# A decoder trunk's prefix brought in two column parts, with gates and two key/value tiles run on the front part first

## The chip, the cores and the metric

One Trainium2 chip, all 8 of its cores in one launch, with no exchange between them. The time is the device time of the slowest core, in microseconds (us). The kernel before takes 600.99 us, the median of 3 runs (599.97 to 601.49).

## The reference

One layer of a hybrid decoder, for a prompt of 1024 tokens and for 8 samples of 4 new tokens each. The model width is 1024.

```python
shift1, scale1, gate1, shift2, scale2, gate2 = adaln_terms(c, p['w_ada'], p['b_ada'])
h = rms_norm(x, p['g_pre_mix']) * (1.0 + scale1) + shift1
z = jnp.einsum('btd,de->bte', h, p['w_in'])
mq, mk, mv, mo, mif, dq, dk, dv, gm, gd = split_columns(z)
```

The two mixers (an mLSTM with input and forget gates from `mif`, and differential attention) read their keys and values (`mk`, `mv`, `dk`, `dv`; 4 heads x 128 each) for the whole prefix. Then come a merge, an output projection, and an MLP with a short convolution. All is float32.

## The kernel before

Each core owns 128 prompt tokens and one sample. It computes the keys and values of the whole prefix itself: 1024 prompt columns and 4 sample columns, XW = 1028, with features on the 128 partitions. The model width is KT = 8 feature tiles, so `x`, `h_hi` and `h_lo` are 128 x 8 x 1028.

**Two halves.** The products over the prefix are made of fp32r matmuls. h is split into `h_hi` (rounded) and `h_lo` (the rest), and a weight tile into `w_hi` and `w_lo`. One key/value tile is, for each k of 8, three pairs of halves (hi hi, hi lo, lo hi) on three column pieces, cut at CUTS = 0, 344, 688, 1028: 9 matmuls. The gate product "if" has both weight halves side by side in one tile (`wif_halves`), so 6 matmuls. `of_prefix` (L512 to L518) issues them. There are 16 key/value tiles, two to a weight chunk of 1 MB.

**Weights.** SyncE (SP) issues every chunk in the order of the list CHUNKS, into four slots of `w_raw`; a chunk waits until the one four places ahead has been used (L354 to L363). The first entries are modulation chunk 0, key/value chunk 0, and modulation chunks 1 to 7. Ahead of all this SP issues the prefix x in four transfers of two feature tiles each (L346), and the small vectors (L347).

**The prologue.** ScalarE squares each feature tile of x and VectorE adds pairs. TensorE sums over the partitions with a matrix of 1/1024 ("rs", L487), and ScalarE turns the sums into `rstd` with Ln and Exp (`norm`, L983, L985). For modulation, `ada_rows` makes 32 small matmuls (L432), ScalarE copies the row (L1006), `ada_turn` turns it into columns (L441), and VectorE adds the bias (`ada_cols`, L1254, L1256). For each k, VectorE scales x in place (L1293: a piece of 4 sample columns and two of 512), ScalarE adds the shift and rounds to `h_hi` (L1016), and VectorE makes `h_lo` for the sample columns and the first 512 (L1284). For k = 1 to 6 GpSimd makes `h_lo` of the last 512 columns (L399) from a full h that ScalarE writes for it (L1019). GpSimd also makes `w_lo` of tiles 0 and 1 (L392).

**TensorE's order** (L536 to L583): modulation steps 0 and 1; then for each k the gate product and key/value tile 0, with the modulation steps that come between them; then key/value tiles 1 to 15, each over all k. ScalarE copies the gate rows out of PSUM (L1031 to L1034) and the tiles (L1050), and splits weights two tiles ahead (L999). VectorE computes the gate sequence (cumulative sums and maxima on 4 partitions, L1311 to L1340), and the low weight halves (L1278).

Each engine runs its own instructions strictly in the written order. Steps are counted on one semaphore for each engine (`T`, `A`, `G`, `V` for TensorE, ScalarE, GpSimd, VectorE), and a wait names the step that it needs.

## Time and profile before

| what | value |
|---|---|
| median time of 3 runs | 600.99 us |
| profiled execution: span of its slowest core | 583.1 us |
| spans of the eight cores | 575.3 to 583.1 us |
| TensorE busy in the span | 540.6 us (93%) |
| VectorE, ScalarE, GpSimd busy | 311.9, 158.2, 22.9 us |
| bytes moved by DMA | 101.10 MB, mean 173 GB/s |

The span runs from the first to the last instruction of a core. A run's time holds the span and what lies around it. The profiled execution has no separate time of its own beside its span, so the difference between 600.99 and 583.1 stands for what lies around it. All times within the execution count from the start of the span, and are of core 0, the slowest, unless another core is named.

### The profile page before, as it was taken

Reading aid. Unit: us, or ns where it says so; the run is one execution under the profiler, and the core shown is the slowest. Engines: PE = TensorE matmul, PEld = TensorE weight load, DVE = VectorE, ACT = ScalarE, POOL = GpSimd, SP = SyncE. Lnnn points to the kernel's source line nnn. Section 1 sums busy time; section 2 is a strip of 40 time slices with the busy share of each in tenths; the row PEclk is TensorE's granted clock in tenths of the full one; section 3 lists DMA queues with packets and bytes.
Section 4 is the critical chain, followed back from the end, with each engine's and each line's share of the span. In section 5 each row is a group of like instructions: output and inputs, shape, how many; then the busy total and the mean of one; then the engine's idle time right before and its main releaser. Section 6 shows DMA issues by size and latency. Waiting matters only on the chain.

```text
span 583.1 us, 11327 instructions; the slowest of 8 cores (575.3 to 583.1 us)
## 1 busy us (share of the span) xinstructions
PE 540.6 (93%) x4240; PEld 521.9 (90%) x4240; DVE 311.9 (53%) x692; ACT 158.2 (27%) x402; POOL 22.9 (4%) x23
## 2 busy tenths in 40 slices
PE   1669999999999999999999989999998999999994
PEld 0458899999999999999889888998997999999994
DVE  1379669377775567721879487565404444443003
ACT  3556641121111122015251324124325311111002
POOL 0043200000000000004000000000000000000000
PEclk9968999999999999998999899699997999999998
DMA  8969710405160642629621122023679888888871
GB/s 232 314 223 332 245 46 28 145 2 173 45 217 17 202 133 85 210 84 298 207 74 73 72 74 74 6 101 123 210 251 328 294 289 289 289 289 289 289 249 38
DMA packets 15188, 101.10 MB, mean 173 GB/s; under 512 B 1924, under 2 KB 2056, under 8 KB 3488
## 3 DMA queue, kind: packets, MB, share of 16 engines
q1 hardware_dynamic: 14400, 98.23, 50.4%
q0 software_dynamic: 720, 2.14, 1.2%
q8 instruction: 35, 0.57, 0.4%
q14 instruction: 17, 0.14, 0.1%
q10 hardware_dynamic: 16, 0.02, 0.0%
HBM read 98.70 MB, written 1.68 MB: 172 GB/s over the span
## 4 chain that ended last, share of the span: by engine, by line
PE 80%; DVE 7%; DMA 4%; issue 4%; ACT 3%; POOL 1%; DVEq 0%; SPq 0%; ACTq 0%; POOLq 0%
PE ps L516 31%; PE ps L417 25%; PE ps L950 7%; DMA x<-x_prefix 3%; PE ps L665 2%; PE ps L453 2%; PE ps L618 2%; DVE x L1293 2%; DVE s_t_sum L1445 1%; PE ps L872 1%; PE ps L921 1%; PE ps L722 1%; PE ps L532 1%; PE ps L432 1%; DMA w_raw<-weights 1%
## 5 line engine op out<-in xcount | busy, mean ns | idle before, releaser
L516 PE MATMUL ps<-h_hi,w_hi 128*128 128x344 f32 (+1 forms) x384 | 83.6, 326 | 0.4 <-ACT g_i L1034 0.4
L516 PE MATMUL ps<-h_lo,w_hi 128*128 128x344 f32 (+1 forms) x384 | 81.5, 320 | 0.0
L516 PE MATMUL ps<-h_hi,w_lo 128*128 128x344 f32 (+1 forms) x384 | 81.1, 319 | 0.0
L417 PE MATMUL ps<-h,w_raw 128*128 128x134 f32 x640 | 73.6, 277 | 0.0
L417 PEld LDWEIGHTS ps<-h,w_raw 128*128 128x128 f32 x640 | 73.5, 189 | 0.0
L1269 DVE SCALAR_TENSOR_TENSOR v_d<-w_raw,vec,v_d 128x256 f32<-128x256 f32 x168 | 67.6, 477 | 0.1
L516 PEld LDWEIGHTS ps<-h_lo,w_hi 128*128 128x128 f32 x384 | 64.7, 189 | 0.0
L516 PEld LDWEIGHTS ps<-h_hi,w_lo 128*128 128x128 f32 x384 | 64.4, 189 | 0.0
L516 PEld LDWEIGHTS ps<-h_hi,w_hi 128*128 128x128 f32 x384 | 63.5, 189 | 0.9 <-issue 0.8
L417 PE MATMUL ps<-ho,w_raw 128*128 128x134 f32 x448 | 60.4, 299 | 0.0
L417 PEld LDWEIGHTS ps<-ho,w_raw 128*128 128x128 f32 x448 | 58.6, 209 | 0.6 <-issue 0.4
L1254 DVE TENSOR_SCALAR ada<-ps,vec 128x2 f32<-128x2 f32 x32 | 8.0, 275 | 61.9 <-PE ps L453 51.4
L950 PE MATMUL ps<-g_ff,w_raw 128*128 128x134 f32 x352 | 40.4, 277 | 0.0
L950 PEld LDWEIGHTS ps<-g_ff,w_raw 128*128 128x128 f32 x352 | 40.3, 190 | 0.0
L1050 ACT ACTIVATE vt<-ps 128x344 f32<-128x344 f32 (+1 forms) x24 | 9.2, 456 | 87.3 <-PE ps L516 87.3
L487 PE MATMUL ps<-sq,ones_d 128*128 128x344 f32 (+1 forms) x24 | 10.6, 602 | 15.3 <-DVE sq L1228 15.3
L1204 ACT ACTIVATE a_ext<-ps 128x134 f32<-128x134 f32 x22 | 6.2, 281 | 65.0 <-PE ps L417 60.0
L1591 DVE TENSOR_SCALAR a_ext<-a_ext,vec 128x2 f32<-128x2 f32 x22 | 5.0, 228 | 34.5 <-ACT a_ext L1204 32.2
L487 PEld LDWEIGHTS ps<-sq,ones_d 128*128 128x128 f32 x24 | 5.9, 258 | 19.4 <-issue 18.6
L1609 DVE TENSOR_SCALAR y<-ps,ada 128x4 f32<-128x4 f32 (+1 forms) x16 | 3.2, 279 | 36.6 <-ACT sq_y L1212 36.6
L1293 DVE SCALAR_TENSOR_TENSOR x<-x,ada,rstd 128x512 f32<-128x512 f32 (+1 forms) x24 | 20.3, 895 | 1.1 <-issue 0.2
L1278 DVE TENSOR_TENSOR w_lo<-w_raw,w_hi 128x1024 fp32r<-128x1024 f32 x14 | 17.0, 1216 | 5.4 <-ACT w_hi L999 5.4
(263 smaller groups left out, 746.9 us busy)
## 6 DMA issues: line engine op xcount, KB each, us to landing
w_raw<-weights SPq DMA_DIRECT2D x87, 1024.0 KB, 6.8
x<-x_prefix SPq DMA_DIRECT2D x4, 1028.0 KB, 13.3
cst<-consts SPq DMA_DIRECT2D x1, 586.0 KB, 13.1
xo<-x_own SPq DMA_DIRECT2D x1, 536.0 KB, 14.9
y<-y SPq DMA_DIRECT2D x2, 268.0 KB, 2.1
state<-state_C POOLq DMA_DIRECT2D x1, 512.0 KB
C_prompt<-C_out SPq DMA_DIRECT2D x1, 258.0 KB, 6.9
C_sample<-C_outs SPq DMA_DIRECT2D x1, 258.0 KB, 7.0
```

The lines of the kernel that those rows point to most:

```text
L417: mm = pe.matmul(out, w[:, k, :], rhs[:, k, :], start=(k == 0), stop=(k == kt - 1), skip_group_check=True)
L453: mm = pe.matmul(out[:, P + 2 * t + cond:P + 2 * t + cond + 1], ada_part[:, cond, t, :], ones[:, 0:1], start=True, stop=True)
L487: mm = pe.matmul(bank("rs", i)[:, 0:CUTS[i + 1] - CUTS[i]], ones_d[:], sq[:, 2 * (pair % 2), CUTS[i]:CUTS[i + 1]], start=(pair == 0), stop ...
L516: mm = pe.matmul(bank(*name, i)[:, 0:CUTS[i + 1] - CUTS[i]], w[:, k, :], xh[:, k, CUTS[i]:CUTS[i + 1]], start=first, stop=last)
L618: mm = pe.matmul(out[:, (t - t0) * NQ:(t - t0 + 1) * NQ], kt_m[:, h, t * P:(t + 1) * P], q_m[:, h, Q0:OWN], start=True, stop=True)
L665: mm = pe.matmul(out[:, 0:DH + 1], wk[:, t, :], v_m[:, t, h, :], start=(t == 0), stop=(t == NKT - 1))
L950: mm = pe.matmul(outs[j // 3][:, j % 3 * OWN:(j % 3 + 1) * OWN], w[:, t, j, :], g_ff[:, f, :], start=(f == 0 and j % 3 == 0), stop=(f == F ...
L1050: act.activation(dst[:, CUTS[i]:CUTS[i] + n], out[:, 0:n], ACT.Copy, scale=scale).then_inc(*A.step("kv" if i < 2 else "kt", j, i))
L1254: dve.tensor_scalar(ada[:, p_ * KT + k, :], out[:, P + 2 * t:P + 2 * t + 2], bias, vec[:, v:v + 1], ALU.add, ALU.mult).then_inc(*V.step(*n ...
L1269: dve.scalar_tensor_tensor(out=ada_part[:, cond], in0=w[:, :, k, :], scalar=c_t[:, k, cond:cond + 1], in1=ada_part[:, cond], op0=ALU.mult, ...
L1278: dve.tensor_tensor(w_lo[:, j % 2], tiles2(slot_of(chunk_at("kv", j // 2)))[:, j % 2], w_hi[:, j % 2].bitcast(F32), ALU.subtract).then_inc ...
L1293: dve.scalar_tensor_tensor(out=x[:, k, cols], in0=x[:, k, cols], scalar=col(SCALE1, k, cond), in1=rstd[:, cols], op0=ALU.mult, op1=ALU.mul ...
```

## The change

The prefix columns are cut at 688. The front 688 columns of x come first, in four transfers, behind the small vectors; the back 340 (with the sample's 4) come after modulation chunk 7. Key/value chunk 0 gets a buffer of its own, in memory of `vt` that is used only later, so the four slots hold modulation chunks from the start. The mean square is taken for the front alone (ScalarE squares one tile of a pair, VectorE the other), and later for the back alone. TensorE runs the gate product and key/value tiles 0 and 1 over the front columns for each k, with turn k+1 and rows k+2 of the modulation in between. Then it takes the back's mean square, and then the same three products over the back columns for each k. GpSimd keeps only the low half of the gate weights. VectorE makes all of `h_lo` and the low halves of tiles 0 and 1. The lambda terms move ahead of the squares. ScalarE copies results out between the back tiles.

```diff
+FRONT = CUTS[2]
+FRONT_CUTS = ((0, slice(0, CUTS[1])), (0, slice(CUTS[1], FRONT)))
+BACK_CUTS = ((1, slice(SEQ, XW)), (0, slice(FRONT, SEQ)))
...
+APART = CHUNKS.index(("kv", 0))
...
+    w_first = nc.alloc_sbuf_tensor_at("w_first", [P, CW], F32, offset=vt_at)
+    w_hi2 = nc.alloc_sbuf_tensor_at("w_hi2", [P, KT, P], F32R, offset=vt_at)
+    w_lo2 = nc.alloc_sbuf_tensor_at("w_lo2", [P, KT, P], F32R, offset=vt_at + KT * P * 4)
...
+    def turn_of(c):
+        return c - (c > APART)
+
     def slot_of(c):
-        return w_raw[:, c % SLOTS, :]
+        return w_first[:] if c == APART else w_raw[:, turn_of(c) % SLOTS, :]
...
+            sp.dma_start(vec[:], d_vec).then_inc(vec_loaded, 16)
             for i in range(4):
-                sp.dma_start(x[:, 2 * i:2 * i + 2, :], d_x[:, 2 * i:2 * i + 2, :]).then_inc(x_loaded[i], 16)
-            sp.dma_start(vec[:], d_vec).then_inc(vec_loaded, 16)
+                sp.dma_start(x[:, 2 * i:2 * i + 2, 0:FRONT], d_x[:, 2 * i:2 * i + 2, 0:FRONT]).then_inc(x_loaded[i], 16)
+            in_slots = []
             for c, name in enumerate(CHUNKS):
                 if c == 1:
                     sp.dma_start(wif[:], d_wif).then_inc(wif_loaded, 16)
                 if name == ("kv", 1):
+                    for i in range(4):
+                        sp.dma_start(x[:, 2 * i:2 * i + 2, FRONT:XW], d_x[:, 2 * i:2 * i + 2, FRONT:XW]).then_inc(x_loaded[4 + i], 16)
+                if name == ("kv", 2):
                     sp.dma_start(cst[:], d_cst).then_inc(cst_loaded, 16)
                     sp.dma_start(xo[:], d_xo).then_inc(xo_loaded, 16)
-                if c >= SLOTS:
-                    old = CHUNKS[c - SLOTS]
+                if c == APART:
+                    sp.dma_start(slot_of(c), d_w[c]).then_inc(first_loaded, 16)
+                    continue
+                if len(in_slots) >= SLOTS:
+                    before_c = in_slots[-SLOTS]
+                    old = CHUNKS[before_c]
                     if old in ADA_BEHIND.values():
                         sp.wait_ge(*V.after("ada_sum", *old[1:]))
-                    elif old == ("kv", 0):
-                        sp.wait_ge(*G.after("w_lo", 1))
                     elif old[0] == "kv":
                         sp.wait_ge(*V.after("w_lo", 2 * old[1] + 1))
                     else:
-                        sp.wait_ge(*T.after("used", c - SLOTS))
-                sp.dma_start(slot_of(c), d_w[c]).then_inc(w_loaded[c % SLOTS], 16)
+                        sp.wait_ge(*T.after("used", before_c))
+                in_slots.append(c)
+                sp.dma_start(slot_of(c), d_w[c]).then_inc(w_loaded[turn_of(c) % SLOTS], 16)
...
-            ada_rows(SCALE1, 1)
-            take_banks("if", banks=(0, 1, 2))
-            take_banks("kv", 0, banks=(3, 4, 5))
+            for i in range(2):
+                product("if", i, banks=(i,))
+                product("kv", 0, i, banks=(2 + i,))
+                product("kv", 1, i, banks=(4 + i,))
+            pe.wait_ge(*freed("if", 0))
+            pe.wait_ge(*freed("if", 1))
+            pe.wait_ge(*freed("kv", 0, 0))
             pe.wait_ge(*G.after("wif_lo"))
             for k in range(KT):
-                if 1 <= k < KT - 3:
-                    ada_rows(SCALE1, k + 3)
-                pe.wait_ge(*V.after("h_lo", k))
+                pe.wait_ge(*V.after("h_lo", k, 0))
+                of_prefix(("if",), ((wif_halves, h_hi), (wif_halves, h_lo)), k, (0, 1))
                 if 0 < k < KT - 1:
-                    pe.wait_ge(*G.after("h_lo", k))
-                of_prefix(("if",), ((wif_halves, h_hi), (wif_halves, h_lo)), k)
+                    ada_turn(SCALE1, k + 1)
+                if k == 0:
+                    pe.wait_ge(*V.after("w_lo", 0))
+                of_prefix(("kv", 0), key_pairs(0), k, (0, 1))
+                if k == 0:
+                    ada_rows(SCALE1, 1)
+                    pe.wait_ge(*V.after("w_lo", 1))
+                of_prefix(("kv", 1), key_pairs(1), k, (0, 1))
                 if k == 0:
                     ada_turn(SCALE1, 1)
-                    ada_rows(SCALE1, 2)
-                    pe.wait_ge(*G.after("w_lo", 0))
-                of_prefix(("kv", 0), key_pairs(0), k)
-                if k == 0:
-                    ada_turn(SCALE1, 2)
-                    ada_rows(SCALE1, 3)
-                if k + 3 < KT:
-                    ada_turn(SCALE1, k + 3)
-            for j in range(1, KV_TILES):
-                if j == 1:
-                    pe.wait_ge(*G.after("w_lo", j))
-                else:
-                    pe.wait_ge(*V.after("w_lo", j))
-
-                take_banks("kv", j, banks=(6, 7, bank_of["if", 0]) if j == 1 else ((3, 4, 5), (0, 1, 2))[j % 2])
+                if k + 2 < KT:
+                    ada_rows(SCALE1, k + 2)
+
+            product("rs", 2, banks=(6,))
+            pe.wait_ge(*freed("rs", 2))
+            for pair in range(KT // 2):
+                pe.wait_ge(*V.after("sq_sum", pair, 2))
+                mm = pe.matmul(bank("rs", 2)[:, 0:XW - FRONT], ones_d[:], sq[:, 2 * (pair % 2), 0:XW - FRONT],
+                               start=(pair == 0), stop=(pair == KT // 2 - 1))
+                mm.then_inc(*T.step("sq_used", KT // 2 + pair))
+            T.also("rs", 2)
...
+            for k in range(KT):
+                pe.wait_ge(*V.after("h_lo", k, 1))
+                of_prefix(("if",), ((wif_halves, h_hi), (wif_halves, h_lo)), k, (2,))
+                for j in range(2):
+                    of_prefix(("kv", j), key_pairs(j), k, (2,))
...
+            act.wait_ge(*T.after("lam"))
+            act.activation(lam[:, 2:4], bank("lam")[:, 0:2], ACT.Exp).then_inc(*A.step("lam"))
+            for pair in range(KT // 2):
+                act.wait_ge(x_loaded[pair], 16)
+                if pair >= 2:
+                    act.wait_ge(*T.after("sq_used", pair - 2))
+                act.activation(sq[:, 2 * (pair % 2), :], x[:, 2 * pair, 0:FRONT], ACT.Square).then_inc(*A.step("sq", pair))
...
+            def high(k, cuts):
+                for cond, cols in cuts:
                     act.wait_ge(*V.after("h", k, cols.start))
                     act.activation(h_hi[:, k, cols], x[:, k, cols], ACT.Identity, bias=shift(k, cond)).then_inc(*A.step("h_hi", k, cols.start))
-                if 0 < k < KT - 1:
-                    act.wait_ge(*A.after("h_hi", k, cols.start))
-                    act.activation(x[:, k, cols], x[:, k, cols], ACT.Identity, bias=shift(k, cond)).then_inc(*A.step("h_full", k))
+
+            def square_back(pair):
+                act.wait_ge(x_loaded[KT // 2 + pair], 16)
+                act.wait_ge(*T.after("sq_used", KT // 2 + pair - 2))
+                for i in range(2):
+                    act.activation(sq[:, 2 * (pair % 2) + i, 0:XW - FRONT], x[:, 2 * pair + i, FRONT:XW], ACT.Square).then_inc(*A.step("sq_back", pair, i))
+
+            for k in range(KT):
+                high(k, FRONT_CUTS)
                 if k == 0:
+                    split(0)
                     split(1)
-                    ada_to_row(SCALE1, 1)
-                if k + 2 < KT:
-                    ada_to_row(SCALE1, k + 2)
-
-            for i in range(3):
+                if k + 1 < KT:
+                    ada_to_row(SCALE1, k + 1)
+                if k == KT - 2:
+                    square_back(0)
+            for pair in range(1, KT // 2):
+                square_back(pair)
+            norm(rstd[:, FRONT:XW], "rs", 2)
...
+            keys_values(0, (0,))
+            for k in range(KT):
+                high(k, BACK_CUTS)
+                if k == 1:
+                    keys_values(0, (1,))
+                if k in (2, 3):
+                    keys_values(1, (k - 2,))
+                if k == 5:
+                    split(2)
+                if k in (4, 6):
+                    gates_out(k // 2 - 2)
+            gates_out(2)
+            keys_values(0, (2,))
+            keys_values(1, (2,))
+            split(3)
...
+            def h_of(k, cuts, back):
+                for cond, cols in cuts:
+                    dve.scalar_tensor_tensor(out=x[:, k, cols], in0=x[:, k, cols], scalar=col(SCALE1, k, cond), in1=rstd[:, cols], op0=ALU.mult, op1=ALU.mult).then_inc(*V.step("h", k, cols.start))
+                for cond, cols in cuts:
                     dve.wait_ge(*A.after("h_hi", k, cols.start))
-                    dve.scalar_tensor_tensor(out=h_lo[:, k, cols], in0=x[:, k, cols], scalar=col(SHIFT1, k, cond), in1=h_hi[:, k, cols].bitcast(F32), op0=ALU.add, op1=ALU.subtract).then_inc(*V.step("h_lo", k))
-
+                    dve.scalar_tensor_tensor(out=h_lo[:, k, cols], in0=x[:, k, cols], scalar=col(SHIFT1, k, cond), in1=h_hi[:, k, cols].bitcast(F32), op0=ALU.add, op1=ALU.subtract).then_inc(*V.step("h_lo", k, back))
+
+            def squares_back(pair):
+                buf = 2 * (pair % 2)
+                dve.wait_ge(*A.after("sq_back", pair, 1))
+                cols = slice(0, XW - FRONT)
+                dve.tensor_tensor(sq[:, buf, cols], sq[:, buf, cols], sq[:, buf + 1, cols], ALU.add).then_inc(*V.step("sq_sum", pair, 2))
 
             dve.wait_ge(*V.after("b1", SCALE2))
+            ada_cols(SCALE1, 0)
+            dve.wait_ge(*A.after("rstd", "rs", 1))
+            for k in range(KT):
+                if k:
+                    ada_cols(SCALE1, k)
+                dve.wait_ge(*V.after("ada", SCALE1, k))
+                h_of(k, FRONT_CUTS, 0)
+                if k == 0:
+                    split(0)
+                    split(1)
+                if k == KT - 2:
+                    squares_back(0)
+            for pair in range(1, KT // 2):
+                squares_back(pair)
             dve.wait_ge(*A.after("rstd", "rs", 2))
             for k in range(KT):
-                ada_cols(SCALE1, k)
-                dve.wait_ge(*V.after("ada", SCALE1, k))
-                for cond, cols in H_CUTS:
-                    dve.scalar_tensor_tensor(out=x[:, k, cols], in0=x[:, k, cols], scalar=col(SCALE1, k, cond), in1=rstd[:, cols], op0=ALU.mult, op1=ALU.mult).then_inc(*V.step("h", k, cols.start))
-                h_low(k)
-            dve.wait_ge(*V.after("h_lo", KT - 1))
-            dve.wait_ge(*G.after("h_lo", KT - 2))
+                h_of(k, BACK_CUTS, 1)
+            split(2)
...
```

## Rows read from the trace of the kernel before

**Rows 1.** The page: the span, and section 1, busy us (share) xinstructions.

```profile
span 583.1 us, 11327 instructions; the slowest of 8 cores (575.3 to 583.1 us)
...
PE 540.6 (93%) x4240; PEld 521.9 (90%) x4240; DVE 311.9 (53%) x692; ACT 158.2 (27%) x402; POOL 22.9 (4%) x23
```

**Rows 2.** Chain of waits, 0 to 130 us: start, us, what held it.

```profile
2.49 18.50 DMA x<-x_prefix
...
28.66 1.29 DVE lam L1240
...
38.38 5.94 DMA w_raw<-weights
...
69.43 39.83 PE ps L516 x252
```

**Rows 3.** Timeline of PE: start, us, line, operation [idle before it, releaser].

```profile
12.67 6.66 PE L487 MATMUL ps<-sq,ones_d 128*128 128x344 f32 x12 [12.67 <-DVE sq L1228]
...
23.91 1.97 PE L487 MATMUL ps<-sq,ones_d 128*128 128x344 f32 x6 [1.66 <-DVE sq L1228]
...
35.86 1.20 PE L516 MATMUL ps<-h_hi,wif_halves 128*128 128x344 f32 x3 [1.80 <-DVE h_lo L1284]
...
49.47 0.28 PE L441 MATMUL ps<-vec,ada_row 128*128 128x4 f32 x2
...
53.15 0.28 PE L441 MATMUL ps<-vec,ada_row 128*128 128x4 f32 x2
...
69.43 0.71 PE L516 MATMUL ps<-h_hi,w_hi 128*128 128x344 f32 x3 [0.41 <-ACT g_i L1034]
...
80.81 0.63 PE L516 MATMUL ps<-h_hi,w_hi 128*128 128x344 f32 x3
```

**Rows 4.** ScalarE: timeline; then groups, 24 to 67 us (busy, mean ns).

```profile
24.82 0.55 ACT L983 ACTIVATE rstd<-ps,eps 128x344 f32<-128x344 f32 x1 [1.68 <-PE ps L487]
...
27.49 0.49 ACT L985 ACTIVATE rstd<-rstd 128x340 f32<-128x340 f32 x1
...
67.42 0.45 ACT L1031 ACTIVATE g_f<-ps 4x344 f32<-4x344 f32 x1 [2.11 <-PE ps L516]
...
L1016 ACT ACTIVATE h_hi<-x,ada 128x512 fp32r<-128x512 f32 x16 | 11.3, 722 | 6.8 <-DVE x L1293 6.6
...
L1016 ACT ACTIVATE h_hi<-x,ada 128x4 fp32r<-128x4 f32 x8 | 2.3, 290 | 3.1 <-DVE x L1293 3.1
...
L999 ACT ACTIVATE w_hi<-w_raw 128x1024 fp32r<-128x1024 f32 x2 | 2.1, 1048 | 0.4 <-DMA w_raw<-weights 0.4
```

**Rows 5.** VectorE: timeline; then groups, 24 to 67 us.

```profile
23.24 1.37 DVE L1228 TENSOR_TENSOR sq<-sq 128x344 f32<-128x344 f32 x3 [2.26 <-ACT sq L976]
...
49.86 0.28 DVE L1254 TENSOR_SCALAR ada<-ps,vec 128x2 f32<-128x2 f32 x1 [0.58 <-PE ps L441]
...
50.37 2.50 DVE L1293 SCALAR_TENSOR_TENSOR x<-x,ada,rstd 128x4 f32<-128x4 f32 x3
...
73.31 1.22 DVE L1311 TENSOR_TENSOR g_i<-g_i,g_sum 4x1028 f32<-4x1028 f32 x1 [5.63 <-ACT g_i L1034]
...
96.43 1.21 DVE L1278 TENSOR_TENSOR w_lo<-w_raw,w_hi 128x1024 fp32r<-128x1024 f32 x1
...
L1284 DVE SCALAR_TENSOR_TENSOR h_lo<-x,ada,h_hi 128x512 fp32r<-128x512 f32 x10 | 7.4, 745 | 0.6 <-ACT h_hi L1016 0.2
...
L1284 DVE SCALAR_TENSOR_TENSOR h_lo<-x,ada,h_hi 128x4 fp32r<-128x4 f32 x8 | 1.7, 210 | 0.0
```

**Rows 6.** Stretches: busy by engine (x), PEclk, DMA, GB/s; last: core 1.

```profile
36.00:39.00 3.00, 3.00 (x28) 2.92 (x32) 0.63 (x3) 0.00 (x0) 2.30 (x1) 0.50 0.04 16
...
20.00:36.00 16.00, 7.67 (x81) 5.46 (x82) 9.47 (x22) 9.48 (x17) 3.66 (x3) 0.78 0.95 302
...
60.00:66.00 6.00, 4.06 (x24) 3.83 (x25) 5.77 (x11) 3.38 (x6) 2.05 (x2) 1.00 1.00 340
```

**Rows 7.** DMA issues: KB each, median us from issue to landing.

```profile
x<-x_prefix SPq DMA_DIRECT2D x4, 1028.0 KB, 13.3
```

More of the change, by code:

```diff
@@ L479, in _ @@
             pe.wait_ge(*V.after("ones"))
-            for i in range(3):
-                product("rs", i)
-                if reused("rs", i):
-                    pe.wait_ge(*freed("rs", i))
+            pe.wait_ge(vec_loaded, 16)
+            product("lam", banks=(2,))
+            pe.wait_ge(*V.after("lam_p"))
+            pe.matmul(bank("lam")[:, 0:2], ones[:], lam[:, 0:2], start=True, stop=True).then_inc(*T.step("lam"))
+            for i in range(2):
+                product("rs", i, banks=(i,))
             for pair in range(KT // 2):
-                for i in range(3):
+                for i in range(2):
                     pe.wait_ge(*V.after("sq_sum", pair, i))
@@ new lines, in _ @@
+            product("kv", 0, 2, banks=(2,))
+            product("kv", 1, 2, banks=(6,))
+            pe.wait_ge(*freed("if", 2))
+            pe.wait_ge(*freed("kv", 0, 2))
+            pe.wait_ge(*freed("kv", 1, 2))
+            for k in range(KT):
[3 more added lines that the diff above has]
+                    of_prefix(("kv", j), key_pairs(j), k, (2,))
+            for j in range(2, KV_TILES):
+                pe.wait_ge(*V.after("w_lo", j))
+                take_banks("kv", j, banks=((3, 4, 5), (0, 1, 2))[j % 2])
@@ L1221, in _ @@
             dve.memset(ones[:], 1.0).then_inc(*V.step("ones"))
-            for pair in range(KT // 2):
-                dve.wait_ge(*A.after("sq", 2 * pair + 1))
-                buf = 2 * (pair % 2)
-                for i in range(3):
-                    cols = slice(CUTS[i], CUTS[i + 1])
-                    dve.tensor_tensor(sq[:, buf, cols], sq[:, buf, cols], sq[:, buf + 1, cols], ALU.add).then_inc(*V.step("sq_sum", pair, i))
             dve.wait_ge(vec_loaded, 16)
```

119 lines of the change are left out of this document (56 added, 63 removed).

## The prediction

> **What bounds the kernel now.** I read the page first: TensorE (PE) is busy for 540.6 of the 583.1 us of the profiled execution's slowest core [rows 1]. About 17.9 us lie around the span (600.99 - 583.1); I take these as unchanged, so a shift of the span is added to the median of the runs shown, 600.99. A first prologue has to end before PE can run without a gap. The chain of waits [rows 2] shows it: the last of four transfers of the prefix lands 18.50 us after 2.49, lambda's little chain and a weight chunk of 5.94 us follow, and from 69.43 the chain is PE alone: 252 products of the key/value tiles with nothing between. So the question is a single one: at what time do the gate product ("if") and key/value tiles 0 and 1 end? In the trace they end at 80.81, where the first product of tile 2 starts [rows 3]. Whatever moves that point moves all PE work behind it, as PE is the chain from there. I call it E.
>
> PE's stake in it is fixed. The three products take 192 matmuls of 344 columns. Tile 1 alone is 72 of them from 69.43 to 80.81, 0.158 us each, so 30.3 us before and after. Eight modulation steps (32 small matmuls and a turn) take 1.3 us each: a tile of 15 matmuls and one step spans 3.68, from 49.47 to 53.15. What the change can move is the start and the holes.
>
> **Part 1, the start.** The first product starts at 35.86 [rows 3]. Its last x transfer lands at 21.0 [rows 2]. The changed kernel needs 247 KB of vectors and 2818 KB of front columns instead of 4112 KB. By bytes, (21.0 - 1.1) x 3065/4112 = 14.8, which would be 15.9; some 2 us of the beginning move little and don't shrink, and later transfers mix in as they do now (1028 KB each, 13.3 us from issue to landing in the median, [rows 7]). I take 17, bounds 13.5 (bytes alone, without mixing) and 21 (no gain).
> From there to the first product it is 14.8 us now. After: one VectorE (DVE) multiply of 688 columns, 0.95; two of the additions (three take 1.37, [rows 5]), 0.9; two full fp32 matmul pairs, 0.57 per record when cold (12 records in 6.66) and 0.33 later [rows 3], so 1.2 to 2.3; two norms instead of three (24.82 to 27.98 is three, [rows 4]), of which one is left behind the last matmul, 1.05. Lambda's 1.28 us [rows 2] has left the path. Then the modulation columns 0.5, and h, h_hi, h_lo of the last 344 columns. These come from the 512- and 4-column forms [rows 4, 5]: h_hi 0.290 + 0.432 x 340/508 = 0.58, h_lo and h 0.57. With two h in a row 1.07 + 0.58 + 0.57 and 0.25 of signalling: 2.5. Sum 17 + 8.4 to 9.5, first product at 26.5. That is 9.4 us earlier than now.
>
> **Part 2, the front loop.** In tile k=0, PE must wait for the first low weight half, whose high and low halves now both stand behind h (ScalarE 1.05, DVE 1.2, [rows 4, 5]): about 28.3. Then six matmuls, modulation rows 1, six matmuls, turn 1, all at the half clock, as now: 0.50 of full in 36 to 39 [rows 6]. 1.75 + 1.93 + 1.75 from 28.3, with the clock rising somewhere in it: turn 1 starts near 32.7. From a turn's start to the columns is 0.39 us and to h 0.90 (49.47, 49.86, 50.37 in [rows 3, 5]); add 1.07, 0.58, 0.57 and 0.2: the next tile may start 3.3 us after its turn. Tile 1 starts at 36.0 (bounds 31 with full clock and early data, 38).
> Each further k: PE has 16 matmuls, 2.5 us, plus 1.3, so 3.8; now it has 15 and runs at 3.68 (49.47 to 53.15, [rows 3]). The other chain is 0.7 (four gate matmuls ahead of the turn) + 3.3 = 4.0. The slower sets the pace: 4.0. Five of these bring k=6 to 56.0; k=6 has the additions of the first back pair between, 4.5; k=7 has no modulation, 2.5. The front ends at 63.0. GpSimd no longer takes part of h_lo, so the h pair, stretched by it to 2.50 with its third piece [rows 5], becomes clean; that is in the 4.0.
>
> **Part 3, the back columns, which is what the change adds to the path.** First a second root mean square. Squares of back pairs 2 and 3 have to wait until PE has used the buffers, and PE comes to that only after k=7. From 63.0: matmul 0.65, two squares of 340 columns 0.95 (by rule of proportion between the 4- and 512-column forms, [rows 4], 0.5 each), addition 0.5, matmul 0.7, the last pair 0.9 behind it, norm 1.15: 68.0, bounds 67 and 69.5 (cold matmuls).
> Then eight tiles of 340 columns. DVE scales a short and a long piece, waits for ScalarE's h_hi, and subtracts, and being in order it can't start the next tile in the wait. Per tile 0.15 + 0.57 + 0.05 + 0.56 + 0.05 + 0.5 = 1.87 us, while PE's eight matmuls need 1.26. In the present kernel the same wait is filled with a 512-column piece more. Eight tiles: 15.0. ScalarE has the gate copies among them (one is 0.45, [rows 4], four in a row 1.9), twice, of which 1.2 is free time: with the short piece behind it 0.9 each, 1.8. The other copies and the split of tile 2 fit. Last h_lo 68.0 + 16.8 = 84.8, PE's last eight matmuls 1.4: E = 86.2.
>
> **Sum.** E moves from 80.8 to 86.2, +5.4 us: start -9.4; 63.0 - 26.5 = 36.5 us of front for 2/3 of the products and all modulation; 23.2 us of back for 10.1 us of products and 2.3 of norm matmuls. In the 45.0 us from 35.86 to E the present kernel has 38.1 of work (30.3 and six modulation steps) and 6.9 of holes and slow clock. The new one has 59.7 us with 30.3 + 9.1 + 2.3 = 41.7 of work and 18.0 of holes. They outgrow the 9.4 gained.
>
> **What else moves, costed at nothing.** The weight waits: the 5.94 us of [rows 2] go, because the first key/value chunk has a buffer of its own and a fourth modulation chunk is requested at once; modulation rows are then never waited for (rows 3 are needed at 39; the front, the gate weights and five chunks are 8.4 MB, at 302 GB/s [rows 6] 28 us and 2 for the start; cover of some 8 us; if gone, it costs what is missing). The back columns of x queue on SP behind modulation chunk 7, which waits for rows 3 (about 40): landed near 50, needed at 55. The key/value chunk 1 waits behind them on SP, and lands before 60, needed at 78. The halves of tile 2: DVE right behind the last h_lo, 1.2, ready as PE gets there. DVE's gate chain (73.31 to 96.43, [rows 5], 23.1 us with a wait for a weight half in it; I take 20.9) starts at E + 1.2 and reaches the low half of tile 4 at E + 22.1; PE needs it at E + 22.7. That cover is 0.6 us; if DVE is 1 us late, it costs 0.4.
>
> **A page against the change.** The trace shows half clock after PE had short bursts: 0.50 in 36 to 39, behind 7.67 us of work in 16 [rows 6]. At half clock the back tile's eight matmuls take 8 x 0.29 = 2.3 us, more than the 1.87 of DVE. Eight tiles then cost 18.5 + 1, so E = 89. The Trainium skill, TensorE: Matmul & The Clock Gate, "HAM oscillation — how this bites in real kernels", says bursts with waits between them can put the array back to half rate every time. Against that stands core 1, which in 60 to 66 was busy 4.06 of 6 us, the same 0.67 that the back loop has, and was granted 1.00 [rows 6]. By that row the rule doesn't bite here. It stays a rival.
>
> **Rivals.** (a) *Holes smaller at the front*: data by bytes and full clock in k=0 bring tile 1 to 31 to 32; for it, the clock granted over 20 to 36 as a whole was still 0.78 [rows 6]; against it, PE stands idle between the norms and the first product afterwards as it does now. E = 82, time 602. (b) *The back loop goes at PE's pace*: if ScalarE's h_hi of a tile does not stand between DVE's two steps, because DVE gets ahead, eight tiles take 10.1 instead of 16.8 and E = 79.5; with the early start of (a) half reached, 77 to 79, time 598. It decides when a back tile costs DVE and ScalarE under 1.26 us together; against it, the order written is scale, wait, subtract. (c) *Half clock in the back loop, or the DVE chain late by more than its cover*: E = 89 to 91, time 610. (d) *The change doesn't do what it says*, PE starting as late as now because the prefix lands no earlier: 4 us more, 610 as well.
>
> **Chances.** Forecast 606.4, own range 603.5 to 609: 0.57. (a) 0.15, (b) 0.13, (c) and (d) together 0.15. A measurement of this kernel tells apart about 0.3%, 1.8 us. (a) is mostly within it: faster 0.13, same 0.14, slower 0.73. Range 599.3 to 611.5: its lower end leaves (b) out, the upper takes in (c) and (d).
>
> **What would show it.** Right: first product of the gate tile near 26.5; gate rows at 4.0 us intervals; a hole on PE of some 5 us near 63 with four fp32 matmuls in it; back tiles 1.9 us apart, PE waiting for DVE's h_lo in each; tile 2 starting near 86; nothing changed behind it but the shift. Wrong: back tiles under 1.5 us apart, tile 2 starting before 80, or PE time behind it that differs from the present 502.3 us (583.1 - 80.8) by more than 2.

## The result, and the profile after

The changed kernel took 611.91 us (median of 4 runs, 610.27 to 612.23); the kernel before, timed beside it, 601.24 us (599.97 to 602.96). The ratio is 1.0185, 95% interval 1.0163 to 1.0207: slower by 10.7 us. The forecast was 606.4, in a range that ended at 611.5. The direction is right; the size is half of what came, and the time lies outside the range. In some executions the cores of a die ran at a lower granted clock; such dies are left out of the spans, and such executions of the times, that are compared further down.

The page of the changed kernel (slowest core 5; it answers to [rows 1]): span and busy times.

```profile
span 610.5 us, 11384 instructions; the slowest of 8 cores (600.3 to 610.5 us)
PE 562.4 (92%) x4240; PEld 539.6 (88%) x4240; DVE 318.2 (52%) x720; ACT 154.7 (25%) x408; POOL 9.2 (2%) x15
```

PE has the same 4240 matmuls as in [rows 1] and is busy 21.8 us longer with them. So its matmuls are longer, not more. This execution's own time is 612.23, only 1.7 us above its span.

The chain of waits of core 5 at the start (start, us, what held it; it answers to [rows 2]):

```profile
3.48 17.14 DMA w_raw<-weights
...
20.76 1.85 PE ps L449 x32
...
23.12 0.57 PE ps L458 x2
```

The prefix no longer holds the start alone: the chain goes through the first modulation step, its rows and turn. Its chunk lands at 20.62, but that costs only 0.20 us, as PE was busy with the norm's matmuls until 20.55:

```profile
19.16 1.39 PE L508 MATMUL ps<-sq,ones_d 128*128 128x344 f32 x4 [1.69 <-DVE sq L1307]
20.76 1.83 PE L449 MATMUL ps<-w_raw,vec 128*32 128x128 f32 x32 [0.20 <-DMA w_raw<-weights]
23.12 0.56 PE L458 MATMUL ps<-vec,ada_row 128*128 128x4 f32 x2 [0.52 <-ACT ada_row L1039]
```

The timeline of PE on core 5 (start, us, line, operation, idle before it and releaser; it answers to [rows 3]). L530 is the products, L458 the turn, L581 the norm of the back columns.

```profile
27.31 0.91 PE L530 MATMUL ps<-h_hi,wif_halves 128*128 128x344 f32 x2 [3.64 <-DVE h_lo L1351]
...
36.50 0.55 PE L530 MATMUL ps<-h_hi,wif_halves 128*128 128x344 f32 x2 [2.17 <-DVE h_lo L1351]
...
41.92 0.59 PE L530 MATMUL ps<-h_hi,wif_halves 128*128 128x344 f32 x2
...
46.14 0.56 PE L530 MATMUL ps<-h_hi,wif_halves 128*128 128x344 f32 x2 [0.18 <-DVE h_lo L1351]
...
50.32 0.55 PE L530 MATMUL ps<-h_hi,wif_halves 128*128 128x344 f32 x2 [0.20 <-DVE h_lo L1351]
...
51.02 0.28 PE L458 MATMUL ps<-vec,ada_row 128*128 128x4 f32 x2
...
63.24 0.55 PE L530 MATMUL ps<-h_hi,wif_halves 128*128 128x344 f32 x2 [1.56 <-DVE h_lo L1351]
...
65.86 1.30 PE L581 MATMUL ps<-sq,ones_d 128*128 128x340 f32 x4
68.31 1.56 PE L581 MATMUL ps<-sq,ones_d 128*128 128x340 f32 x4 [1.15 <-DVE sq L1357]
73.39 0.62 PE L530 MATMUL ps<-h_hi,wif_halves 128*128 128x340 f32 x1 [3.51 <-DVE x L1348]
```

Each gate row opens one front tile. The first tile takes 9.2 us (27.31 to 36.50), the second 5.4, the following 4.2; the front ends at 65.86, and PE does four pairs of norm matmuls with waits around them. Key/value tile 2, whose start is E in the prediction, starts at 89.71. From here on "front tile" and "back tile" stand for one step k of the front or the back loop, and "tile 2" for that key/value tile.

The second front tile is not the same on all cores. On four of the eight (1, 3, 5 and 7) it takes 5.4 us; on the other four 4.2, and there the first one takes 9.9 to 10.1 in place of 9.0 to 9.4. Core 4:

```profile
36.21 0.55 PE L530 MATMUL ps<-h_hi,wif_halves 128*128 128x344 f32 x2 [2.18 <-DVE h_lo L1351]
...
40.38 0.56 PE L530 MATMUL ps<-h_hi,wif_halves 128*128 128x344 f32 x2 [0.19 <-DVE h_lo L1351]
```

VectorE (DVE) on core 5 in the back columns: h_lo of one back tile, then the next tile's scaling.

```profile
75.11 0.70 DVE L1348 SCALAR_TENSOR_TENSOR x<-x,ada,rstd 128x4 f32<-128x4 f32 x2
75.82 0.22 DVE L1351 SCALAR_TENSOR_TENSOR h_lo<-x,ada,h_hi 128x4 fp32r<-128x4 f32 x1
76.58 0.57 DVE L1351 SCALAR_TENSOR_TENSOR h_lo<-x,ada,h_hi 128x336 fp32r<-128x336 f32 x1 [0.53 <-ACT h_hi L1051]
77.06 0.70 DVE L1348 SCALAR_TENSOR_TENSOR x<-x,ada,rstd 128x4 f32<-128x4 f32 x2
```

1.95 us per tile (75.11 to 77.06), with a wait for ScalarE's h_hi of 0.53 inside each, as the forecast had it (1.87).

Stretches of core 5: us, then busy time of PE, its weight loads, DVE, ScalarE and GpSimd, then the granted clock, DMA share, GB/s (they answer to [rows 6]).

```profile
39.00:42.00 3.00, 3.00 (x39) 2.37 (x37) 1.23 (x3) 0.84 (x2) 0.00 (x0) 0.60 0.55 205
72.00:76.00 4.00, 2.61 (x9) 2.65 (x10) 2.90 (x9) 2.18 (x6) 0.00 (x0) 0.51 0.00 0
500.00:550.00 50.00, 50.00 (x385) 50.00 (x384) 17.93 (x61) 5.84 (x24) 0.00 (x0) 0.86 0.73 252
```

The same late stretch in the profile of the kernel before, on its slowest core:

```profile
500.00:550.00 50.00, 50.00 (x439) 50.00 (x438) 15.51 (x53) 5.29 (x21) 0.00 (x0) 1.00 0.84 290
```

Here is a mistake of reading. PE is full in both, but does 439 matmul instructions at 1.00 and 385 at 0.86. Below it turns out that this is the chip and the execution, not the change. The profiled execution of before, 583.1 us long, thus had a faster clock than the runs of 601 beside it must have had, and my "17.9 us around the span" was not around it.

### The profile page after: what moved, and what is told of

It is laid out like the page before. It is cut to its first block, busy times and chain, and to the rows that moved or that the text cites. A ratio compares the mean times of both kernels' runs of the same rounds, so it can differ in the third digit from the quotient of the medians.

```text
span 610.5 us, 11384 instructions; the slowest of 8 cores (600.3 to 610.5 us)
## 1 busy us (share of the span) xinstructions
PE 562.4 (92%) x4240; PEld 539.6 (88%) x4240; DVE 318.2 (52%) x720; ACT 154.7 (25%) x408; POOL 9.2 (2%) x15
## 4 chain that ended last, share of the span: by engine, by line
PE 79%; DVE 8%; DMA 4%; ACT 4%; issue 3%; DVEq 0%; SPq 0%; ACTq 0%
PE ps L530 29%; PE ps L434 24%; PE ps L983 7%; DMA w_raw<-weights 4%; PE ps L449 2%; PE ps L698 2%; DVE h_lo L1351 2%; PE ps L470 2%; PE ps L905 1%; PE ps L954 1%; DVE x L1348 1%; DVE s_t_sum L1526 1%; ACT h_hi L1051 1%; PE ps L651 1%; PE ps L755 1%
## 5 line engine op out<-in xcount | busy, mean ns | idle before, releaser
L530 PE MATMUL ps<-h_hi,w_hi 128*128 128x344 f32 (+1 forms) x384 | 87.8, 330 | 0.1
L530 PE MATMUL ps<-h_lo,w_hi 128*128 128x344 f32 (+1 forms) x384 | 85.0, 323 | 0.0
L530 PE MATMUL ps<-h_hi,w_lo 128*128 128x344 f32 (+1 forms) x384 | 84.9, 323 | 0.0
L434 PE MATMUL ps<-h,w_raw 128*128 128x134 f32 x640 | 83.5, 300 | 0.0
L434 PEld LDWEIGHTS ps<-h,w_raw 128*128 128x128 f32 x640 | 83.3, 212 | 0.0
L530 PEld LDWEIGHTS ps<-h_lo,w_hi 128*128 128x128 f32 x384 | 66.1, 191 | 0.0
L530 PEld LDWEIGHTS ps<-h_hi,w_lo 128*128 128x128 f32 x384 | 65.9, 191 | 0.0
L530 PEld LDWEIGHTS ps<-h_hi,w_hi 128*128 128x128 f32 x384 | 64.5, 192 | 1.0 <-issue 0.9
L983 PE MATMUL ps<-g_ff,w_raw 128*128 128x134 f32 x352 | 45.5, 299 | 0.0
L983 PEld LDWEIGHTS ps<-g_ff,w_raw 128*128 128x128 f32 x352 | 45.4, 210 | 0.0
L1096 ACT ACTIVATE vt<-ps 128x344 f32<-128x344 f32 (+1 forms) x24 | 9.2, 456 | 87.3 <-PE ps L530 87.3
L530 PE MATMUL ps<-h_hi,wif_halves 128*128 128x344 f32 (+1 forms) x24 | 8.3, 402 | 14.3 <-DVE h_lo L1351 9.2
L1051 ACT ACTIVATE h_hi<-x,ada 128x344 fp32r<-128x344 f32 (+2 forms) x32 | 15.3, 507 | 20.4 <-DVE x L1348 20.3
L530 PEld LDWEIGHTS ps<-h_hi,wif_halves 128*128 128x128 f32 x24 | 4.5, 214 | 17.6 <-issue 17.6
L1351 DVE SCALAR_TENSOR_TENSOR h_lo<-x,ada,h_hi 128x344 fp32r<-128x344 f32 (+2 forms) x32 | 14.9, 485 | 7.9 <-ACT h_hi L1051 7.8
```

The costliest lines, as they stand in the source:

```text
L434: mm = pe.matmul(out, w[:, k, :], rhs[:, k, :], start=(k == 0), stop=(k == kt - 1), skip_group_check=True)
L530: mm = pe.matmul(bank(*name, i)[:, 0:CUTS[i + 1] - CUTS[i]], w[:, k, :], xh[:, k, CUTS[i]:CUTS[i + 1]], start=first, stop=last)
L983: mm = pe.matmul(outs[j // 3][:, j % 3 * OWN:(j % 3 + 1) * OWN], w[:, t, j, :], g_ff[:, f, :], start=(f == 0 and j % 3 == 0), stop=(f == F ...
L1051: act.activation(h_hi[:, k, cols], x[:, k, cols], ACT.Identity, bias=shift(k, cond)).then_inc(*A.step("h_hi", k, cols.start))
L1096: act.activation(dst[:, CUTS[i]:CUTS[i] + n], out[:, 0:n], ACT.Copy, scale=scale).then_inc(*A.step("kv" if i < 2 else "kt", j, i))
L1351: dve.scalar_tensor_tensor(out=h_lo[:, k, cols], in0=x[:, k, cols], scalar=col(SHIFT1, k, cond), in1=h_hi[:, k, cols].bitcast(F32), op0=AL ...
```

## The experiments

Eleven runs on three chips, none of them with the low late clock of the first result. The chips differ in the late clock and so in their times; comparisons are within a chip. "Tile 2" is the start of the first product of tile 2, mean of the eight cores of the profiled execution: 80.1 us for the kernel before (80.3 and 79.8 in two profiles), 89.3 for the changed one. "Span" is the mean core span over all executions, less that of the kernel before on the same chip and die, and then the mean over the two dies (one die alone for the third row). By how the dies of one row differ, this column is good to about 1 us where there are many executions, and to 2 us where there are one or two: the kernel before against itself came out at -0.1 on one die (one execution) and -2.1 on the other (two).

| kernel | tile 2 | shift of tile 2 | shift of the mean span |
|---|---|---|---|
| VectorE ahead in the back | 85.9 | +5.8 | +5.5 |
| squares under the front | 87.6 | +7.5 | +8.5 |
| both, and gate copies earlier | 83.1 | +3.0 | +2.9 |
| the change again | 89.6 | +9.5 | +11.3 |
| holes filled | 88.0 | +7.9 | +7.1 |
| turn first | 91.6 | +11.5 | +11.6 |
| back part early | 80.3 | +0.2 | +0.2 |
| before, delayed at tile 2 | 89.6 | +9.5 | +9.7 |
| turn first, rows earlier | 87.5 | +7.4 | +7.8 |
| all together | 77.6 | -2.5 | -2.8 |

**The kernel before, again** (unchanged).

> The kernel before, unchanged, profiled a second time. The first profile had a span of 583.1 us and a clock of 1.00 in the up and down projections (470 to 550 us of the span), while the changed kernel's had 610.5 us and 0.86 to 0.87 there; the timed medians differ by 10.7 us only. Theory A (all of the loss lies ahead of tile 2, the rest is chip state): this profile shows the late stages at about 0.87 too, a span near 599 us, and the time from the start of tile 2 to the end within 3 us of the changed kernel's 520.8. Rival B (the change also slows the later stages): the late stages stay at 1.00 and the span near 583.

It ran in 584.54 us, with a span of 582.8 on its slowest core and this row on core 0:

```profile
500.00:550.00 50.00, 50.00 (x439) 50.00 (x438) 15.53 (x53) 5.28 (x21) 0.00 (x0) 1.00 0.83 285
```

The late clock was 1.00, not 0.87. So an execution of this kernel with a span of 583 takes about 585, and the 601 of the first runs belongs to another clock. The expectation that 0.87 would come back was wrong. That a span of 583 and a time of 601 don't belong to one execution is shown; that the kernel before ran at about 0.86 in the first runs as well was not traced, and is concluded from its time there.

**VectorE one tile ahead in the back loop.**

```
h_scale(0)
for k in range(KT):
    if k + 1 < KT: h_scale(k + 1)      # scaling of the next tile
    h_rest(k)                          # h_lo of this one, behind ScalarE
```

> Changed kernel, but in the back loop VectorE scales tile k+1 before it subtracts tile k, so its wait for ScalarE's h_hi is filled. Theory A (the back loop runs at VectorE's in-order pace, 1.95 us a tile against 1.26 of matmuls): back tiles come at ScalarE's pace, some 12.4 us for eight instead of 15.6 plus 1.3; tile 2 starts at about 86.3 instead of 89.7; time 3 us under the changed kernel, about 608.5. Rival B (the back loop's length is the half clock of its first tiles, 2.3 us each): first tiles stay at 2.3 us, gain under 1 us.

Tile 2 came at 85.9. PE's back tiles on core 5:

```profile
71.98 0.62 PE L530 MATMUL ps<-h_hi,wif_halves 128*128 128x340 f32 x1 [3.51 <-DVE x L1348]
...
74.39 0.48 PE L530 MATMUL ps<-h_hi,wif_halves 128*128 128x340 f32 x1
...
76.38 0.32 PE L530 MATMUL ps<-h_hi,wif_halves 128*128 128x340 f32 x1
...
77.62 0.32 PE L530 MATMUL ps<-h_hi,wif_halves 128*128 128x340 f32 x1
```

With the order turned round PE goes through a tile in 1.24 us (76.38 to 77.62), and the waits for DVE are gone but one. The first two tiles take 2.41 and 1.99, with matmuls at half clock (0.48 each against 0.32); there PE has become the pace. Of the changed kernel's loss, 3.4 us (89.3 to 85.9) hang on the order in which VectorE's two steps are written.

**The squares of the back columns under the front loop** (pairs 2 and 3 in columns of their own, so that they need not wait for PE).

> Changed kernel, but the squares of back pairs 2 and 3 have columns of their own, so all four pairs of squares and their additions are done under the front loop, and only the four norm matmuls and the norm follow it. Theory A (5.2 us from the front's end to the back's rstd, 3.5 of them for squares that wait for buffers): first back product at 70.5 to 71.5 instead of 73.4, tile 2 at about 87.2, time about 609.5. Rival B (the hole only lets the clock fall or moves the wait elsewhere): no change of the time.

The first back product starts at 71.3 (mean of the cores; 72.9 in the changed kernel), tile 2 at 87.6: 1.7 us of the hole were squares held up by their buffers.

**Both, and the gate copies of the first front part moved into the hole.**

> Both of the former edits, and the gate rows of the first column piece are copied out by ScalarE before the back's norm instead of among the back tiles. Theory A: the savings add up, back loop near 11.5 us, tile 2 at about 83, time about 605.5; still slower than the kernel before by 3 to 5 us. Rival B: as soon as the holes close, PE at half clock bounds the back loop (2.3 us a tile for the first tiles), tile 2 not before 86, time 608.

Tile 2 at 83.1, 6.2 us before the changed kernel's. If the two former terms add as they stand, 3.4 and 1.7, about 1.1 is left for the copies; these were not moved alone.

**The change again, beside the kernel before.**

> The changed kernel unaltered, timed in rounds against the kernel before on the same chip. Theory A (the whole loss lies ahead of tile 2's first product): tile 2 starts at 89.3 us (mean of the cores; 79.9 to 80.3 before), and executions with full late clocks stand 9.0 us apart, about 593.8 against 584.8. Rival B (something behind tile 2 costs too): the difference stays at the first result's 10.7 us with tile 2 still at 89.3.

Tile 2 at 89.6, as before; but the mean span is 11.3 us above that of the kernel before, not 9.5 (12.1 on one die, 10.5 on the other). Neither theory by itself: 9.5 us lie ahead of tile 2, some 1.8 behind it, if a column good to 1 or 2 us can say so.

**TensorE's idle stretches filled**: dummy fp32 128x128 products, 9 ahead of the first gate product, 6 behind modulation rows 2, 12 ahead of the back part.

> The changed kernel plus dummy fp32 128x128 products whose results nobody reads: 9 before the first gate product, 6 after the second group of modulation rows, 12 in the hole between the front part and the back part. Theory A (the low granted clock at the front part's second tile and at the first back tiles follows TensorE's idle stretches, and costs about 2 to 2.5 us together): those stretches show the granted clock at 1.00, the second front tile takes 4.2 instead of 5.4 us and the first two back tiles about 1.9 each instead of 2.3 to 2.4, tile 2 starts near 87. Rival B (VectorE paces those tiles and the clock costs nothing): granted clock rises, tile 2 stays at 89.3. Rival C (the dummies stand in the way): tile 2 later than 89.3.

Core 5, the starts of the first three front tiles, then the stretches of the changed kernel that had 0.60 and 0.51:

```profile
26.91 0.56 PE L530 MATMUL ps<-h_hi,wif_halves 128*128 128x344 f32 x2 [1.61 <-DVE h_lo L1362]
...
35.09 0.55 PE L530 MATMUL ps<-h_hi,wif_halves 128*128 128x344 f32 x2 [0.64 <-DVE h_lo L1362]
...
39.27 0.56 PE L530 MATMUL ps<-h_hi,wif_halves 128*128 128x344 f32 x2 [0.18 <-DVE h_lo L1362]
...
39.00:42.00 3.00, 2.82 (x22) 2.72 (x18) 1.59 (x5) 0.74 (x2) 0.00 (x0) 1.00 0.70 232
72.00:76.00 4.00, 3.04 (x17) 2.46 (x16) 2.90 (x9) 2.52 (x7) 0.00 (x0) 1.00 0.00 0
```

The clock is at 1.00 in both. The second front tile takes 4.2 us instead of 5.4, and tile 0 takes 8.2 instead of 9.2. The second front tile takes 4.2 on all eight cores; the first gets faster on five (3 to 7), where tile 2 comes at 87.1, and keeps half clock on the other three (9.6 to 9.8). In the mean tile 2 comes at 88.0; 1.6 us gained, less than the 2 to 2.5 expected. Filling PE's idle stretches thus takes most of the low clock away, and that saves time in the front, where PE is the pace. In the back it saves none: from the first back product to tile 2 it is 16.32 us on core 6, whose granted clock stayed at 1.00 there (70.31 to 86.63), and 16.32 on core 5 of the changed kernel (73.39 to 89.71), since DVE paces either.

**The next turn ahead of the gate product.**

```
-  gate product k
   ada_turn(k + 1)
+  gate product k
```

> The changed kernel, with the transposes of the next modulation chunk issued ahead of this chunk's gate product in the front loop, so that VectorE's chain for the next tile starts while TensorE is still at this one. Theory A (the front period of 4.18 us is the product of this tile and the chain of the next one laid end to end in part): the period falls to about 3.85, tile 2 starts near 87.5, time 1.8 us less than the changed kernel's. Rival B (VectorE's own work or the arrival of the modulation chunks is the period): it stays 4.1 to 4.2 and tile 2 at 89.3.

Both were wrong: the period (from one front tile to the next) grew to 4.54 and tile 2 came at 91.6. Core 5:

```profile
50.05 0.28 ACT L1039 ACTIVATE ada_row<-ps 128x128 f32<-128x128 f32 x1 [1.38 <-PE ps L449]
50.44 0.30 PEld L458 LDWEIGHTS ps<-vec,ada_row 128*128 128x128 f32 x2 [0.79 <-issue]
50.47 0.35 PE L458 MATMUL ps<-vec,ada_row 128*128 128x4 f32 x2 [0.55 <-ACT ada_row L1039]
```

The turn needs ScalarE's copy of the rows that PE wrote last in the tile before. Until now the gate product covered that copy; without it PE stands 0.55 us. Neither theory had this wait.

**The same with the modulation rows earlier**, between the products of key/value tiles 0 and 1.

> The changed kernel, with two moves in the front loop: the transposes of the next modulation chunk ahead of this tile's gate product (as in the run where the period grew to 4.54 us), and the modulation rows of the chunk after that between this tile's products of key/value tile 0 and 1, so that their copy by ScalarE is done when the transposes want it. Theory A (the front period is a loop: gate product 0.7 us, then transposes, columns, scaling, high half, low half 3.5 us; the earlier attempt lengthened it only because the transposes then waited 0.79 us for ScalarE's copy of the rows): period 3.75 to 3.9, the front part ends 2 us earlier, tile 2 starts at 87.3. Rival B (the modulation chunks do not land fast enough for this): TensorE waits for w_raw, period stays at 4.2, tile 2 at 89.3. Rival C (the transposes still wait for something on ScalarE): period 4.5, tile 2 near 91.

The period is 3.95 us and PE has no wait in it; the rows of core 5 for one front tile:

```profile
49.22 0.28 PE L458 MATMUL ps<-vec,ada_row 128*128 128x4 f32 x2
49.35 0.57 PE L530 MATMUL ps<-h_hi,wif_halves 128*128 128x344 f32 x2
...
51.11 1.08 PE L449 MATMUL ps<-w_raw,vec 128*32 128x128 f32 x32
...
53.17 0.28 PE L458 MATMUL ps<-vec,ada_row 128*128 128x4 f32 x2
```

Tile 2 at 87.5 (87.3 expected). PE's own work of a front tile is thus 3.95 us, and the chain through DVE and ScalarE had stretched it to 4.18.

**The back part prepared under the front loop**: the back columns of x requested ahead of modulation chunk 4, squares and sums in front tiles 1 to 4, norm matmuls in tile 4, norm in tile 5, and VectorE ahead as above. Two more things move in it: ScalarE's gate copies come later in the back loop, and VectorE makes the low half of key/value tile 4 earlier in its gate chain.

> The changed kernel with the back part prepared under the front loop: the back columns of x requested ahead of modulation chunk 4, their squares, sums and norm done in the shadow of front tiles 1 to 5, and VectorE's back tiles issued one ahead of TensorE's. Theory A (front period, hole behind the front part and VectorE's pace in the back part are the whole of the loss, and two of them can be covered): no idle stretch of TensorE between the last front tile and the first back tile, tile 2 starts at 77 to 79, time 1 to 3 us below the kernel before. Rival B (the extra ScalarE and VectorE work in the front loop lengthens its period by 0.3 us or more per tile, and the x transfer delays chunk 4): tile 2 at 81 to 83, time 1 to 3 us above it.

Core 5, last front tile and first back tiles:

```profile
66.27 0.55 PE L532 MATMUL ps<-h_hi,wif_halves 128*128 128x344 f32 x2 [1.19 <-DVE x L1357]
...
69.95 0.39 PE L532 MATMUL ps<-h_hi,wif_halves 128*128 128x340 f32 x1 [0.91 <-DVE x L1357]
...
71.25 0.32 PE L532 MATMUL ps<-h_hi,wif_halves 128*128 128x340 f32 x1
```

The hole of 7.5 us (65.86 to 73.39 above) is down to 0.9, and back tiles take 1.25 to 1.3 from the first. Tile 2 comes at 80.3 and the time is that of the kernel before: ratio 1.0000 (95% interval 0.9972 to 1.0029). I expected 77 to 79. Front tile 4 takes 6.2 us, since the norm matmuls cost PE there what they cost in the hole, and the last front tile waits 1.2.

**All together**: the last two, with dummies around front tile 0.

> Everything that shortened the stretch, together: the back part prepared under the front loop and VectorE's back tiles issued ahead, rows and transposes of the front loop moved earlier, and dummy products in the two idle stretches of TensorE around front tile 0 that keep its granted clock at full speed. Theory A (the terms add): tile 2 starts at 80.3 - 2 (period) - 1.3 (clock) = 77 us, 3 us earlier than in the kernel before; time 0.993 to 0.996 of the kernel before. Rival B (with the squares and sums in the same loop, VectorE or ScalarE becomes its period, 4.1 us or more): tile 2 at 79 to 80, same time as before. Rival C (earlier rows take transfers away from the back columns of x): squares late, norm in tile 4 stalls, tile 2 at 80 to 82.

Tile 2 at 77.6 and 588.9 us (mean) against 592.5 for the kernel before on that chip: ratio 0.9937 (0.9891 to 0.9982). This version is faster than the kernel before, by 0.6%, and so by the table than the changed one. On core 5 the dummies did not keep the clock up in tile 0, though they did in its twin above:

```profile
28.15 0.91 PE L532 MATMUL ps<-h_hi,w_hi 128*128 128x344 f32 x2 [0.69 <-DVE w_lo L1362]
```

0.91 us for a pair is half clock, though the gate product at 26.59, 1.6 us earlier, was still at full, and 18 dummy passes had ended at 24.7.

**The kernel before with a delay at tile 2**: 40 dummy products ahead of it, which hold it up by 8.9 us on core 5.

> The kernel before, with 40 dummy fp32 128x128 products on TensorE ahead of tile 2's first product, about 9.3 us of work by the 0.116 us per pass of the dummies run so far; nothing else moved. Theory A (a delay at tile 2 is passed on one to one, and the 2 us by which the changed kernel's cores end later than its tile 2 explains are low-clock stretches of TensorE in the attention and MLP stages, which depend on where work falls): mean span of the cores 9 to 11.5 us above that of the kernel before. Rival B (the stages behind have slack in their weight loads that a later tile 2 uses up, or gives back): the mean span grows by under 8 us. Rival C (nothing but the delay is passed on): exactly the delay within 0.5 us, and the changed kernel's further 2 us are its own.

Core 5:

```profile
82.52 9.09 PE L568 MATMUL ps<-ones_d 128*128 128x128 f32 x80
91.37 0.72 PE L516 MATMUL ps<-h_hi,w_hi 128*128 128x344 f32 x3
```

Tile 2 is 9.5 us later than in the other profiles of this kernel and the mean span 9.7 us longer (9.5 and 9.8 by die). A delay at that point is passed on one to one: the stages behind take up none of it, and add nothing beyond the scatter. So what the changed kernel may have behind tile 2 is not a consequence of being late.

## Why the prediction was right or wrong

Core 5 of the changed kernel, by the prediction's steps:

- **Start.** First product 27.31 for 26.5, and that near by luck. The last front transfer lands at 17.4 for 17. But the terms named behind it add up to 7.1 to 8.2 us, not to the "8.4 to 9.5" of the sum; 10.0 were measured. What was left out is the first modulation step, which stands behind the norm's matmuls in PE's order: the norms end at 22.2, the columns come only at 24.2 where 0.5 behind the norms was counted, and h to h_lo took 3.1 for 2.5. "Modulation rows are then never waited for" failed too, but by 0.20 us only. (The 2818 KB beside 4112 are in another unit; both by the profile's count are 2752 and 4112, which would move the estimate by 0.3 us.)
- **Tile 0.** Next tile 36.50 for 36.0. Half clock in it was expected; it cost 1 us, by the filled kernel.
- **Front period.** Tiles 1 to 5 were to take 20.0 us and took 22.2 (36.50 to 58.67). Two steps were mis-sized. The loop 0.7 + 3.3 is 0.7 + 3.48, 4.18 in all (51.02 to 54.50 from the turn to the next tile). And tile 1 ran into a half clock for which the prediction had nothing: 5.42 us, after PE had stood 2.17 us ahead of it, 1.2 more than a tile of the loop. The filled kernel shows that it was the clock. On the cores where tile 1 took 4.2, tile 0 lost some 0.8 us more, so that the two together took 14.0 to 14.9 us on all cores, where 9.5 + 4.0 were forecast.
- **End of the front.** Tile 6 took 4.57 for 4.5 and tile 7 2.62 for 2.5. The front ends at 65.86 for 63.0.
- **Norm of the back.** 5.24 for 5.0, by the mechanism named, as the run with the squares moved showed.
- **Back loop.** 17.0 us from the norm to the last h_lo (88.11) for 16.8, and 1.6 behind it for 1.4. The mechanism, DVE in order and waiting for ScalarE in each tile, was shown by turning the order round.

So E is 89.7 for 86.2: 0.5 + 2.2 + 0.2 + 0.2 + 0.2 + 0.2 = 3.5 us, most of it in the front period, which is the term of the sum that was mis-sized. In the mean of the cores E moved by 9.0 (80.3 to 89.3) against the 5.4 forecast.

**What lies around the span.** The step "about 17.9 us lie around the span (600.99 - 583.1)" is wrong: 1.7 us do. The rest is put down to granted clock, as the profiled execution was not of the kind of the runs shown. For the sum it did no harm, since a shift of E is the same in both. It made my last test useless: the time behind E was to stay at 502.3 and is 520.8, and nearly all of the 18.5 is low clock (granted clock short of 1.00, added up behind E: 34.7 us against 16.0). A row of the late stretch, core 5 of the changed kernel (us, PE's busy time, granted clock, DMA share, GB/s):

```profile
500.00:502.00 2.00, 2.00 (x17) 0.81 0.90 365
```

It is not the kernel that sets this: the run with everything together had 1.00 on core 0 and 0.91 on core 5 of the same execution.

```profile
500.00:550.00 50.00, 50.00 (x439) 50.00 (x438) 13.78 (x47) 4.21 (x17) 0.00 (x0) 1.00 0.85 282
500.00:550.00 50.00, 50.00 (x405) 50.00 (x405) 14.71 (x51) 4.69 (x19) 0.00 (x0) 0.91 0.78 269
```

The Trainium skill, TensorE: Matmul & The Clock Gate, "Seeing it yourself", says that a peak-current limit takes a whole die to 13/16 once three of its cores run dense matmuls. The 0.81 agrees, and on the chip of the last runs the four cores of a die had one level (1.00 or 0.91). The runs on the two other chips don't agree: eight cores at full matmul load had 1.00 there. In one profile (back part early) two cores of a die had 0.93 and 0.94 over 500 to 550, and the two others 1.00. Here the measurement decides.

**What lies behind E.** "Nothing changed behind it but the shift" missed by 1.7 us in the first result (10.7 - 9.0) and by 1.8 in the second (11.3 - 9.5). This took the time out of the range: 601.24 + 9.0 would have been inside. It is not passed-on delay. Nor is it a wait: behind tile 2 PE is idle for 11.1 us per core in the second profile of the changed kernel (stretches over 0.15 us), and for 10.9 and 13.3 in the two profiles of the kernel before. The granted clock short of 1.00, added up behind tile 2, is 12.9 us per core against 11.0 and 8.8, and without these two parts all three come to 476.4 to 476.8 us. So in the profiles all that the changed kernel has more there is low clock. Whether the change brings it is another matter. Eight kernels of the table run the same stages behind tile 2, but for the few steps named, and their two columns differ by -0.8 to +1.0 us, in the mean by 0.0; the filled kernel has 9.8 us of low clock there. That speaks for scatter of executions and chips, not for a cost of the change, but I don't call it shown; the 1.7 us stay open.

**Half clock in the back loop, and the other rivals.** Half clock there was a rival, and I held core 1's row at 0.67 busy and 1.00 granted against it. The truth lies between. The first two back tiles ran at half clock, 0.51 granted over 72 to 76; then it rose, and PE caught up with DVE. With every burst slow E was to be 89; the trace has it for two of eight and part of a third, and these cost nothing, as the filled kernel's back part is as long. The Trainium skill, TensorE: Matmul & The Clock Gate, "HAM oscillation — how this bites in real kernels", has bursts that start slow every time, in a kernel whose waits are longer than its bursts; here PE worked 1.25 to 1.3 us of each 1.95 once the clock was up, and it stayed up on most cores. Half clock did cost 1.2 us in front tile 1 of core 5, where nobody was slower than PE. What I overlooked is that core 1's row had no wait over 1.2 us in it or shortly ahead of it, and the back loop had one of 3.51 us. Rival (c) named 610 and E = 89 to 91, which is where the numbers came out, but not by its mechanisms: the back loop kept its time, and the front loop lost it, and behind tile 2 PE had no wait over 0.15 us for the next 150 us, so none for a low weight half. Rival (b), the back loop at PE's pace, is what the experiment with VectorE ahead made of it, by an edit that the change doesn't have. Rival (a) did not come, as tile 1 started at 36.5, and (d) neither, as PE started 8.6 us earlier than in [rows 3].

## What to carry to other kernels

Splitting a prologue by columns gives PE an earlier start and then takes it back wherever a smaller tile no longer covers the chain that feeds it: count the chain per tile (here 1.95 us against 1.25 of PE), and let the in-order engine issue the next tile's first step ahead of this tile's wait. Before a step is moved ahead in an in-order queue, look for what the moved-over work was covering (here a copy by ScalarE, without whose cover PE stood 0.55 us in each tile). And before a span is compared with a median of runs, compare the profiled execution's own time and the granted clock of a long, full stretch; here a gap of 3% between them went with the clock, and what lay around the span was 1.7 us.

## What the runs showed of the hardware

- Late, dense stretches (500 to 550 us) were granted 1.00 on two chips (but for two cores in one profile), 1.00 on one die and 0.91 on the other of a third, and 0.86 to 0.87 in the first result. The kernel before had medians of 585.0 and 583.6 us on the first two chips, 592.0 on the third, and 601.2 in the first result.
- After a hole of 2.17 us PE ran at full clock for 1.6 us and then at half for 3.3 on four cores of the changed kernel (pairs of 0.47, then 0.78); on the other four it stayed at full after the same hole. After a hole of 3.51 us it was at half at once on all eight. 6 to 12 dummy products of some 0.25 us each in such holes kept 1.00 on most cores, yet not on all.
- 40 dummy products that held up tile 2 by 8.9 us on core 5, and put it 9.5 later than in the other profiles in the mean, lengthened the spans by 9.7: PE's work behind tile 2 moves as a block.
